# Conv taps three tiles behind their units, late tap loads on ScalarE's queue, and the first tile's chain after each norm on VectorE

### What is the reference?

```python
# layer 0: FFN, conv module, FFN; layer 1: FFN, attention, FFN
h = _modulate(x, shift, scale)                      # per stream
x = _layer_norm(ALPHA * x + g * gate * sublayer(h), ln_g, ln_b)   # g: 0.5 for FFN, 1 for the mixers

def _swiglu(h, w_gate, w_up, w_down):               # 1024 -> 2816 -> 1024
    return (jax.nn.silu(h @ w_gate) * (h @ w_up)) @ w_down

def _conv_module(h, prev, ...):                     # depthwise, causal, 31 taps
    u = h @ pw1_w + pw1_b
    u = u[..., :D_MODEL] * jax.nn.sigmoid(u[..., D_MODEL:])
    u_full = jnp.concatenate([prev, u], axis=1)
    z = depthwise_conv(u_full, dw_w) + dw_b
    z = jax.nn.silu(_layer_norm(z, cln_g, cln_b))
    return z @ pw2_w + pw2_b, u_full[:, -30:]
```

### What was edited?

- Conv: the shifted rows of u get a fourth buffer (four tiles of other allocations), and taps, the last three taps and the conv output of tile d run after unit pair d + 3 instead of d + 2. The tap loads of the last two tiles go from SyncE's queue to ScalarE's. On ScalarE a weight copy stands ahead of the sigmoid. GpSimd copies the conv state inside the running sums, after their tile 4, and it is stored in two parts.
- Norms: VectorE transposes the means straight from PSUM, scales tile 0 as soon as 1/std is there, and modulates tile 0's sample streams itself (first_streams); GpSimd leaves these out. For the norms after the second pointwise and the attention output projection, VectorE does the centering of tiles 4 to 7 too.
- Start: the first pair of adaLN chunks, 12 matmuls whose results nobody reads, then the first two contraction tiles of all four units, then the other pairs.
- Down projection: the three parts of the contraction are taken in reverse order from the second output tile on.
- V: the second half uses banks 4 to 6 and waits for the log forget chain; the third FFN waits for three copies, not four. The Silu table is loaded behind the Ln. Two of the Q refills go ahead of the larger memset.

```diff
@@ -45,6 +45,13 @@
 RING = 4
 NB32 = T // 32
 DOWN_K = ((0, 8), (8, 7), (15, 7))
+
+
+def down_parts(dd):
+
+    return DOWN_K if dd == 0 else DOWN_K[::-1]
+
+
 FFN_UNITS = 2 * FT + 3 * KT
 NK = PAST + DS
...
@@ -114,7 +121,7 @@
 RAW4 = ("raw0", "raw1", "raw0", "raw1")
 GAP_A, GAP_B = ("raw0", "raw1", "H0", "H1"), ("H2", "L0", "L1", "L2")
 GAP_C = ("C0", "C1", "C2", "C3")
-GAP_E, GAP_D, GAP_F = ("E0", "E1", "E2", "E3"), ("raw0", "raw1", "D0", "D1"), ("D2", "D3", "D4", "D5")
+GAP_E, GAP_D, GAP_F = ("E2", "E3", "E0", "E1"), ("raw0", "raw1", "D0", "D1"), ("D2", "D3", "D4", "D5")
 PLACES = (6 * [RAW4] + [GAP_A, GAP_B, GAP_E] + [RAW4] + [GAP_A, GAP_B, GAP_C] + [GAP_D, GAP_F, GAP_E]
           + 6 * [RAW4] + [GAP_A, GAP_B, GAP_E] + 6 * [RAW4] + [GAP_A, GAP_B, GAP_E] + [GAP_D, GAP_F])
...
@@ -172,9 +179,10 @@
         o4 = hid + 4 * KT * UW + 8 * (QUADS + 1) * P
         conv_in = at("conv_in", [P, KT, DB, HIST], o4)
         u4 = at("u4", [P, 3, 4, UW], o4)
-        conv_st = at("conv_st", [P, KT, HIST * NG], o4 + 32 * UW)
-        assert o4 + 4 * KT * DB * HIST <= hid + 3 * BLK and KT * HIST * NG <= 16 * UW
-        assert o4 + 48 * UW <= hid + 2 * FT * T * 4
+        u4_tail = at("u4_tail", [P, 2, UW], o4 + 48 * UW)
+        conv_st = at("conv_st", [P, KT - 1, HIST * NG], o4)
+        assert o4 + 4 * KT * DB * HIST <= hid + 3 * BLK and o4 + 4 * (KT - 1) * HIST * NG <= hid + 3 * BLK
+        assert o4 + 56 * UW <= hid + 2 * FT * T * 4
...
@@ -363,11 +378,22 @@
             return eaten(max(4 * b + kq for b in s for kq in range(4) if PLACES[b][kq][0] in places))
+        def shifted_tile(d, g):
+
+            if d % 4 < 3:
+                return u4[:, d % 4, g]
+            return (u4_own[:], u4_tail[:, 0], u4_tail[:, 1], u4_low[:])[g]
+
         def shifted_rows(queue, d, t):
             for g in range(4):
-                queue.dma_start(u4[32 * t:32 * t + 32, d % 3, g, 0:UR], uF[32 * g:32 * g + 32, d, t:t + UR])\
-                    .then_inc(u4_in[d % 3], 16)
+                queue.dma_start(shifted_tile(d, g)[32 * t:32 * t + 32, 0:UR], uF[32 * g:32 * g + 32, d, t:t + UR])\
+                    .then_inc(u4_in[d % 4], 16)
+
+        def load_taps(queue, d):
+
+            queue.dma_start(taps4[:, d % 2, 0:QUADS], cw_d[d].rearrange("p (q c) -> p q c", q=QUADS))\
+                .then_inc(taps_in[d % 2], 16)
         block = ctx.enter_context(nc.Block())
...
@@ -437,8 +463,9 @@
                     elif 12 <= m < 16:
                         piece(gap[1], m - 12)
                     w_unit(u + 48 + m, m % RING)
-                sp.wait_ge(w_used, u + FFN_UNITS)
                 for kq in range(4):
+                    if kq % 2 == 0:
+                        sp.wait_ge(w_used, u + FFN_UNITS - 2 + kq // 2)
                     piece(gap[2], kq)
...
-
             def conv_tile(d):
                 sp.wait_ge(u_done, 2 + d + 1)
-                if d > 2:
-                    sp.wait_ge(cv_mm, d - 2)
+                if d > 3:
+                    sp.wait_ge(cv_mm, d - 3)
                 for t in range(2):
                     shifted_rows(sp, d, t)
-                if d > 1:
-                    sp.wait_ge(cv_mm, d - 1)
-                    load_taps(d)
-
-            load_taps(0)
-            load_taps(1)
+                if 2 < d < KT - 1:
+                    sp.wait_ge(cv_mm, d - 2)
+                    load_taps(sp, d - 1)
+
+            load_taps(sp, 0)
+            load_taps(sp, 1)
             piece(B_CONV, 0)
             piece(B_CONV, 1)
...
@@ -613,7 +634,7 @@
             def sums(n):
-                for q in (0, 2, 3):
+                for q in ((0,) if n in (2, 5) else (0, 2, 3)):
                     center(n, q)
                 for k in range(1, KT - 1):
                     add_tile(n, k)
@@ -627,6 +648,8 @@
                     pool.wait_ge(ab_done, mi)
                 for k0, nk in PARTS:
                     ks = slice(k0, k0 + nk)
+                    if k0 == 0 and FIRST_STREAMS.get(n) == mi:
+                        continue
                     if mi == 0:
                         pool.wait_ge(ab0_done, k0 // 2 + 1)
                     if n >= 0:
@@ -670,11 +693,16 @@
             for k in range(1, KT - 1):
                 add_tile(1, k)
                 add_square(1, k)
-            for k in range(KT):
-                g.tensor_copy(conv_st[:, k, 0:HIST], uF[:, k, SEQ:SEQ + HIST])
-                op = g.tensor_copy(conv_st[:, k, HIST:].rearrange("p (b t) -> p b t", b=DB),
-                                   uF[:, k, HIST + SEQ:UROW].rearrange("p (b t) -> p b t", b=DB)[:, :, DS:DS + HIST])
-            op.then_inc(convst_ok, 1)
+                if k == 4:
+                    pool.wait_ge(u_done, 2 + KT)
+                    pool.wait_ge(cv_mm, k + 1)
+                    for d in range(KT):
+                        to = conv_st[:, d] if d < KT - 1 else conv_end[:]
+                        g.tensor_copy(to[:, 0:HIST], uF[:, d, SEQ:SEQ + HIST])
+                        op = g.tensor_copy(
+                            to[:, HIST:].rearrange("p (b t) -> p b t", b=DB),
+                            uF[:, d, HIST + SEQ:UROW].rearrange("p (b t) -> p b t", b=DB)[:, :, DS:DS + HIST])
+                    op.then_inc(convst_ok, 1)
             sums(2)
             modulate(2)
             residual(2)
...
@@ -753,7 +782,7 @@
                 a.activation(sqb[:, k % 2], z[:, k, :], ACT.Square).then_inc(sq_done, 1)
             def mean_square(n, following=None):
-                act.wait_ge(mean_ok, n + 1)
+                act.wait_ge(mt_done, n + 1)
...
@@ -831,21 +860,27 @@
             for d in range(KT):
                 j, n = d % 2, U_PW1 + 2 * d
-                if d == 3:
+                if d == 4:
                     shift(1)
+                refill(n + RING, 2 * j)
                 act.wait_ge(w_used, n + 2)
                 act.wait_ge(u_done, d + 1)
                 a.activation(sg[:, j, :], bank[2 * j + 1][:, 0:T], ACT.Sigmoid,
                              bias=pcol("pw1_b", KT + d)).then_inc(sig_done, 1)
-                refill(n + RING, 2 * j)
                 refill(n + RING + 1, 2 * j + 1)
                 act.wait_ge(u_done, 2 + d + 1)
-                if d > 2:
-                    act.wait_ge(cv_mm, d - 2)
-                for t in range(2, 4):
-                    shifted_rows(act, d, t)
-                if d > 2:
-                    square(1, d - 3)
+                if d > 3:
+                    act.wait_ge(cv_mm, d - 3)
+                shifted_rows(act, d, 2)
+                if d == KT - 1:
+                    act.wait_ge(cv_mm, KT - 3)
+                    load_taps(act, KT - 2)
+                shifted_rows(act, d, 3)
+                if d > 3:
+                    square(1, d - 4)
+            square(1, KT - 4)
+            act.wait_ge(cv_mm, KT - 2)
+            load_taps(act, KT - 1)
             square(1, KT - 3)
             square(1, KT - 2)
...
             split_h(M_S2, 2, h32, hH)
-            act.wait_ge(conv_out, 16)
+            act.wait_ge(conv_out, 32)
             ffn(1)
             split_h(M_KV, 3, kv32, kvH)
             for i in range(2):
                 if i == 1:
                     act.wait_ge(lf_chain, 1)
-                    a.activation(lf_e[:], lf_e[:], ACT.Exp, scale=-1.0).then_inc(lfe_done, 1)
-                    act.wait_ge(lfe_done, 1)
...
@@ -897,7 +933,7 @@
                     n = U_V + RING * half + j
                     refill(n + RING, j)
                 for t in range(3):
-                    a.activation(vS[:, t, half * 512:(half + 1) * 512], bank[3 * half + t][:, :], ACT.Copy)\
+                    a.activation(vS[:, t, half * 512:(half + 1) * 512], bank[4 * half + t][:, :], ACT.Copy)\
                         .then_inc(vs_done, 1)
             act.wait_ge(ncx_in, 16)
             a.activation(ncXH[:], ncX[:], ACT.Copy).then_inc(nch_done, 1)
@@ -1025,8 +1061,8 @@
                     v.tensor_tensor(z[:, ks, :], z[:, ks, :],
                                     rstd[:].unsqueeze(1).to_broadcast([P, nk, T]), ALU.mult).then_inc(zn_done, nk)
-                dve.wait_ge(ms_done, n + 1)
-                v.transpose(mT[:].rearrange("p b c -> p (b c)"), mS[:]).then_inc(mt_done, 1)
+                dve.wait_ge(mean_ok, n + 1)
+                v.transpose(mT[:].rearrange("p b c -> p (b c)"), MEAN[:, 0:T]).then_inc(mt_done, 1)
                 dve.wait_ge(mt_done, n + 1)
                 v.tensor_tensor(vC[:, 0], mT[:, :, 0], mT[:, :, 0], ALU.mult).then_inc(m2_done, 1)
                 dve.wait_ge(var_ok, n + 1)
@@ -1034,22 +1070,26 @@
                 dve.wait_ge(vt_done, n + 1)
                 dve.wait_ge(m2_done, n + 1)
                 v.tensor_tensor(vC[:, 1], vT[:, :, 0], vC[:, 0], ALU.subtract).then_inc(vr_done, 1)
+                dve.wait_ge(ms_done, n + 1)
                 mean_out(0, 1)
                 dve.wait_ge(sd_done, n + 1)
                 v.reciprocal(vC[:, 2], vC[:, 1]).then_inc(rc_done, 1)
```

(155 more changed lines are left out.)

11 lines of the change are left out of this document (4 added, 7 removed).

### What did one profiled run look like?

One profiled execution on the slowest core, in us unless ns is written; L12 is line 12 of the kernel. 1 busy time (PEld: TensorE's weight loads), 2 busy tenths in 40 slices (PEclk: granted clock), 3 DMA queues, 4 the chain that ended last, 5 costly groups with the idle time before them and its releaser, 6 DMA issues.

```text
span 1624.5 us, 30901 instructions
## 1 busy us (share of the span) xinstructions
PE 1563.2 (96%) x12406; PEld 1485.8 (91%) x12406; DVE 791.0 (49%) x1171; ACT 603.3 (37%) x882; POOL 265.5 (16%) x286
## 2 busy tenths in 40 slices
PE   5999999999998999999999999999999999999996
PEld 4999999988798999999888999999987789999996
DVE  3433334564587433344653433345557684444444
ACT  2433333342254333333343434333346444333332
POOL 1200002250345000012330000002252161000121
PEclk9999999999999999999999999999999999999998
DMA  9545556379882545556416555556476723333441
GB/s 366 174 164 187 175 203 238 112 269 273 261 339 83 202 169 175 187 208 217 149 54 247 182 187 175 181 194 243 139 275 215 280 92 128 122 124 119 141 143 39
DMA packets 86603, 301.65 MB, mean 186 GB/s; under 512 B 10768, under 2 KB 14016, under 8 KB 85056
## 3 DMA queue, kind: packets, MB, share of 16 engines
q1 hardware_dynamic: 83440, 295.01, 52.6%
q10 hardware_dynamic: 3072, 5.35, 1.2%
HBM read 283.31 MB, written 6.32 MB: 178 GB/s over the span
## 4 chain that ended last, share of the span: by engine, by line
PE 84%; issue 6%; DVE 4%; POOL 2%; ACT 2%; DMA 1%; SPq 0%; ACTq 0%; POOLq 0%; DVEq 0%
PE bank L1402 69%; PE bank L1410 5%; PE bank L1433 2%; PE bank L1611 2%; DMA land<-ADA 1%; DVE z L1018 1%; PE bank L1700 1%; DVE z L1025 1%; PE bank L1669 1%; PE bank L1554 1%; ACT wH L734 1%; PE bank L1647 0%; DVE wL L983 0%; POOL h L637 0%; POOL h L640 0%
## 5 line engine op out<-in xcount | busy, mean ns | idle before, releaser
L734 ACT ACTIVATE wH<-raw 128x1024 fp32r<-128x1024 f32 x328 | 345.1, 1058 | 461.2 <-PE bank L1402 441.3
L983 DVE TENSOR_TENSOR wL<-raw,wH 128x1024 fp32r<-128x1024 f32 x328 | 425.3, 1322 | 181.3 <-ACT wH L734 178.5
L1402 PE MATMUL bank<-hH,wH 128*128 128x384 f32 x1496 | 504.9, 337 | 3.6 <-DVE wL L983 3.6
L1402 PE MATMUL bank<-hH,wL 128*128 128x384 f32 x1496 | 500.3, 334 | 0.0
L1402 PE MATMUL bank<-hL,wH 128*128 128x384 f32 x1496 | 499.8, 334 | 0.0
L1402 PEld LDWEIGHTS bank<-hH,wH 128*128 128x128 f32 x1496 | 280.8, 188 | 11.5 <-issue 9.5
L1402 PEld LDWEIGHTS bank<-hL,wH 128*128 128x128 f32 x1496 | 280.8, 188 | 0.4
L1402 PEld LDWEIGHTS bank<-hH,wL 128*128 128x128 f32 x1496 | 280.7, 188 | 0.0
L1147 DVE TENSOR_TENSOR tmp<-sg,bank 128x384 f32<-128x384 f32 x88 | 48.7, 554 | 441.9 <-PE bank L1402 422.7
L1402 PE MATMUL bank<-hidH,wH 128*128 128x384 f32 x704 | 237.4, 337 | 0.0
L1402 PE MATMUL bank<-hidH,wL 128*128 128x384 f32 x704 | 235.3, 334 | 0.0
(11 more groups left out here) (195 smaller groups left out, 1503.7 us busy)
## 6 DMA issues: line engine op xcount, KB each, us to landing
raw<-W SPq DMA_DIRECT2D x328, 512.0 KB, 4.1
araw<-ADA SPq DMA_DIRECT2D x88, 512.0 KB, 6.1
land<-ADA SPq DMA_DIRECT2D x16, 512.0 KB, 15.1
gapE<-ADA SPq DMA_DIRECT2D x16, 512.0 KB, 5.8
KTb<-kt_d SPq DMA_DIRECT2D x8, 1024.0 KB, 7.1
Vb<-v_d SPq DMA_DIRECT2D x8, 1024.0 KB, 5.2
gapH<-ADA SPq DMA_DIRECT2D x12, 512.0 KB, 6.3
gapL<-ADA SPq DMA_DIRECT2D x12, 512.0 KB, 5.3
```

The lines of the kernel that those rows point to most:

```text
L734: a.activation(wH[:, slot, :], raw[:, slot, :], ACT.Copy).then_inc(w_hi, 1)
L983: v.tensor_tensor(wL[:, slot, :], raw[:, slot, :], wH[:, slot, :].bitcast(F32), ALU.subtract)\
L1402: op = mm(out, tile_w(w, slot, k), m[:, k0 + k, :], start=start and k == 0 and q == 0, stop=stop and k == nk - 1 and q == 2)
```

### How long did it take before?

| | |
|---|---|
| time, median of 3 runs | 1627.3 us (1626.59 to 1629.33) |
| the profiled execution | 1626.28 us, span 1624.5 us |
| TensorE busy | 1563.2 us, 96% |
| VectorE, ScalarE, GpSimd busy | 791.0, 603.3, 265.5 us |
| granted TensorE clock, mean | 0.995 |
| chain of waits: TensorE, issue, VectorE | 84%, 6%, 4% |
| conv stage, taps and units | 351 to 445 us of the span |
| norm and second pointwise projection | 445 to 507 us |
| first two contraction tiles of the first lead, in the chain | 27.38 us, 4.36 us long |

### What happened to the run time?

Change in run time: -0.19%.

The changed kernel takes 1625.78 us (median of 14 runs, 1622.88 to 1627.88) against 1628.57 us for the kernel before (median of 14 runs, 1625.56 to 1630.28). The ratio is 0.9981, 95% interval 0.9974 to 0.9989: about 3 us faster, not 12. The profiled execution took 1623.21 us, span 1621.4 us, granted clock 0.995.

The account below looks back on a forecast made before the run. TensorE, busy 96% of the span, was taken to bound the kernel; the terms sum to 13.4 us, about 12 us after some 1.5 us of new waits, giving 1615.5 us, range 1607 to 1626 us, faster 0.86.

Parts of the forecast that it names:

- The norms, forecast 5.0 us gained: After each norm TensorE waits for hL, 8.2 us in nine waits; a shorter chain saves over 1 us each, 5.0 us.
- Conv, forecast 2.0 us gained: Conv stage: taps three tiles behind bring only TensorE's idle rest, mainly the 1.8 us for the last taps load; 2.0 us.
- its way to a slower kernel: GpSimd's copies and the last tap load delay the conv norm 8 us, extra centerings cost 6 us; 1632 us, slower 0.04.
- The other half of that way: VectorE's extra centerings cost another 6 us in the two projections, part of the case that gives 1632 us.
- The second pointwise projection, forecast 2.0 us: The 2.7 us wait for zs hangs on a busy VectorE; moving GpSimd's centering onto VectorE gains 2.0 us net.
- V, the Q refills and the end, forecast 3.1 us: V's other output banks give 1.6 us for vS, refills ahead of the large memset 1.0 us, the end 0.5 us.
- The start, forecast 1.3 us: The 11.11 us wait for the second adaLN chunk pair is partly filled with 4.36 us of work; gain 1.3 us, not 4.
- New waits, forecast 1.5 us: Some 1.5 us lost to new waits, taken off the 13.4 us sum; no place in the kernel named.

### Why the forecast of a gain was right and its size of 12 us wrong

The forecast was 1615.5 us, 12 us faster, in a range of 1607 to 1626 us; the runs give 3 us faster (1625.8 us, ratio 0.9981). Faster was right. The main cause of the shortfall is the norms: they were to bring 5.0 us and cost time instead. With the norms alone put back the kernel took 1623.5 us, a ratio of 0.9965, against 0.9981 with them changed. With two mends of the conv stage under both (the adaLN pieces held back until the last tap load has landed, and GpSimd's copies of the conv state behind its running sums) it was 0.9935 against 0.9951. Changed, they cost about 2.6 us by the medians; the intervals of each pair overlap, but a gain of 5 us, which would have put the kernel with the old norms at 1.0006 or more, is excluded by its interval of 0.9952 to 0.9979.

**The norms, forecast 5.0 us gained, measured a loss.** The forecast took the sum of TensorE's waits for hL (the low part of the split activations), 8.2 us, as what a shorter chain of the first tile could bring, over 1 us at each norm. Only 5.8 us of that stood ahead of the first tile behind a norm, at three norms (1.5, 1.5 and 2.8 us). The chain did get shorter: tile 0's hL starts 4.6 instead of 6.1 us behind the variance matmul. The step that failed is that TensorE's lead would end sooner by it. TensorE waits at the norm for two things in turn, the first tile and the pair of tiles 2 and 3, and the pair had no slack: before the change TensorE already waited 0.2 to 0.3 us for it behind three of the norms. The 1.5 us saved ahead came back as a wait of 1.8 us for the pair. The pair's matmuls started later, 11.8 to 12.1 instead of 11.6 us behind the variance matmul at four norms. VectorE works in order, and two stream operations of 0.29 us and tile 0's hL now stand ahead of the pair's scaling, which comes 1.2 us later. The pair's hL starts no later by that than before (10.6 us behind the variance matmul at the first norm in both kernels), but it now runs beside an operation of GpSimd and takes 1.33 instead of 0.95 us. Whether GpSimd is the cause of these 0.4 us was not tried alone. With the old order the pair started at 11.6 us again. With only tile 0's hL moved behind the pair's scaling the pair's hL took 0.95 us and ended 0.5 us sooner, TensorE had no wait left for it, and the ratio was 0.9969, but two of the five leads started at a lower granted clock. In the traces the five norm stretches, from variance matmul to the end of the lead, sum to 122.4 us before, 125.1 us changed and 122.5 us with the old norms; 1.6 us of that difference is the clock in one of the leads.

**The clock behind that wait.** The 1.8 us of idle time before the pair stands between a lead's first 24 matmuls and its other 72. In the changed kernel those 72 took 12.8 us behind four norms and 14.3 behind one, where the granted clock was 0.59, near the lower level of 1.2 GHz, for the first 3.6 us:

```profile
503.70:505.40 1.70, 0.00 (x0) 0.00 (x0) 1.45 (x3) 1.26 (x3) 1.28 (x2) 1.00 0.00 0
505.40:509.00 3.60, 3.54 (x12) 3.54 (x13) 3.00 (x4) 0.84 (x1) 0.49 (x1) 0.59 0.01 2
```

The first line is the idle time, the second what follows it. In the four traces that have this order (the changed kernel; the adaLN pieces held back; the centering put back on GpSimd; and the pieces held back with GpSimd's copies moved) 8 of 16 stretches behind an idle time of 1.8 us took 14.3 us, and none of the four behind the third FFN's norm, where it was 1.3 to 1.5 us: 3.1 us lost per execution on the mean. In the three traces with the old order the idle time of up to 1.5 us stands ahead of all 96 matmuls at four norms, and none of those 12 leads was slowed; at the fifth, with 2.8 us, all three took 18.2 to 18.4 us instead of the 17.3 to 17.6 us at the other four. That could be the place of the idle time or its length. The run with tile 0's hL behind the pair's scaling has 1.8 to 2.0 us ahead of all 96 matmuls at four norms, and one of these four leads was slowed; so the place alone does not keep the clock up. Why an idle time of this length is followed by the lower clock in one case and not in another was not settled here.

**Conv, forecast 2.0 us gained, measured 0.9 us lost.** That the stage was full and had no more than its idle time to give was right: TensorE was busy 91.0 of 92.8 us. The step that failed was that the 1.8 us wait for the last tap load would go. Issued 3.4 us earlier, at 431.8 instead of 435.2 us, the load took 7.8 instead of 3.8 us, and TensorE waited 3.35 us: on SyncE's queue it had stood ahead of the adaLN pieces, on ScalarE's it moved beside them. With the pieces held back until it had landed it took 4.0 us and TensorE didn't wait for it. The Trainium skill says in "DMA: Bandwidth & Descriptors", section "Issuing engines are not separate DMA queues", that transfers started by different engines run on the same 16 DMA engines and interleave. By that rule, the two traces agree: 3.8 us alone in front, 7.8 us beside 3 MB of pieces.

Behind that wait lay a second one. With the tap load mended alone the last tap ended 3.3 us sooner, but the statistics ended at 447.4 us as before. TensorE waited 1.9 us for zs, GpSimd's running sum, because GpSimd's 5.4 us of copies of the conv state stood inside the sums, and the statistics behind that wait took 4.5 instead of 2.8 us, at a granted clock of 0.67. With the copies behind the sums as well, the wait for zs was gone, the stretch from the first of the last four tiles' taps to the variance matmul took 22.1 instead of 24.7 us and the kernel 1621.7 us, a ratio of 0.9951, whose interval of 0.9937 to 0.9965 lies clear of the changed kernel's 0.9974 to 0.9989. The ratios make that 4.9 us. The changed kernel's trace is one of the milder ones: in two other runs with the same conv stage the wait for the tap load was 3.8 us, the last taps behind it took 6.4 and 7.3 instead of 4.8 us at granted clocks of 0.73 and 0.64, and the stretch took 27.3 and 27.7 us. The forecast had named both, the copies and the tap load, as its way to a slower kernel; it priced them at 8 us and gave the slower kernel 4 in 100, while the traces show 2.6 to 5.6 us of them inside a gain. The other half of that way, 6 us for VectorE's extra centerings in two projections, did not show in either.

**The second pointwise projection, forecast 2.0 us, measured 2.5, about half of it by the centering.** The wait for zs fell from 2.73 to 1.50 us, and the statistics took 3.2 instead of 4.4 us, as they did not run at a granted clock of 0.57 as before. The second half can't be put down to the change: with the centering put back, and a wait of 2.75 us, the statistics took 3.2 us all the same, and in the run with only the adaLN pieces held back they took 4.7 us behind a wait of 1.48 us. For the first half the mechanism held. GpSimd's 3.7 us of centering had stretched a VectorE operation of 0.3 us to 1.95 and a refill of 1.22 us to 2.87; with the centering on VectorE both were short again. With it put back the wait for zs was 2.75 instead of 1.50 us and the ratio 0.9994 (0.9985 to 1.0004) instead of 0.9981 (0.9974 to 0.9989); these intervals just overlap. The Trainium skill's "GPSIMD Engine Reference", section "1. Specifications", says that GpSimd shares its SBUF interfaces with VectorE and that they contend when a VectorE instruction has two SBUF inputs. By that rule, the trace agrees: both stretched operations have two inputs.

**V, the Q refills and the end, forecast 3.1 us, measured about 3.9.** These are read from one trace of each kernel; no run put them back alone. The wait of 1.6 us for vS went, one of 1.0 us for wL behind the lead went too, and one of 0.8 us for wL inside the lead is new. Between the end of the lead of K and the eighth unit of the third FFN 2.0 us were gained, and the wait of 1.38 us for wL behind the lead of Q went with two of the refills ahead of the larger memset, 1.6 us there. The stretch behind the last variance matmul took 0.3 us less; that this is the direct transpose of the means is argued, not tried.

**The start, forecast 1.3 us, measured 0.7.** The 11.1 us wait was filled as said, but TensorE then stood idle four times between 24 and 37 us, the longest 1.45 us for a landing, and the granted clock was 0.91 and 0.92 in the stretches from 20 to 30 and from 30 to 40 us, where it had been 1.00. The estimate was about twice what was measured; it had no term for these idle times or for the clock.

**New waits, forecast 1.5 us, measured 1.1 in the attention.** The gain of 3.6 us ahead of the attention's scores was 2.5 behind its last values. A new wait of 0.9 us before a score matmul is part of it; its cause was not tried.

### What carries over to other kernels?

A wait that ends last hides the next one. Before a chain's gain is counted, look up how much slack the next operand on the same engine has (here none for the second pair of tiles; and in the conv stage GpSimd's sums took back 1.9 of the tap load's 3.3 us), and whether the operations that speed the first one up stand ahead of the second on an engine that works in order. A transfer moved to another queue to be issued sooner loses its place ahead of the big ones: hold those back until it has landed. And a wait costs more than its length where the clock is lower behind it: look at the granted clock behind each, in more than one trace, before a stage's time is put down to an edit.

### What did the runs show of the hardware that I had not expected?

An idle time of 1.8 us between 24 and 72 matmuls was followed by a granted clock near one half, and 1.55 us lost, in 8 of 16 stretches; one of 1.3 to 1.5 us at the same place in none of 4. Ahead of all 96 matmuls, up to 1.5 us was followed by it in none of 12, 1.8 to 2.0 us in one of 4, and 2.8 to 3.5 us in all 4. Ahead of the statistics of the second pointwise projection it was one of 6 at 1.5 us and one of 2 at 2.7 us. So the same wait can cost its own length in one execution and 1.2 to 2.6 us more in the next.

A tap load of 448 KB took 3.8 us ahead of six loads of 512 KB in its own queue, 7.8 us when the six ran in the other, and 4.0 us in the other queue when the six waited for it.

A subtraction of two SBUF tensors on VectorE (hL, 128x768) took 1.33 instead of 0.95 us where an operation of GpSimd had started 0.1 us ahead of it, at all five norms of the changed kernel; where that operation started 0.2 us behind it, it took 0.95 us, at all five norms of the kernel before and of the one with the old order.
